# Summing the channel tiles of a layer norm on GpSimd ahead of TensorE's product

**Trace summary.** One profiled execution on the slowest core, in us unless ns is written; L12 is line 12 of the kernel. 1 busy time (PEld: TensorE's weight loads), 2 busy tenths in 40 slices (PEclk: granted clock), 3 DMA queues, 4 the chain that ended last, 5 costly groups with the idle time before them and its releaser, 6 DMA issues.

```text
span 268.8 us, 4379 instructions; the slowest of 8 cores (265.9 to 268.8 us)
## 1 busy us (share of the span) xinstructions
PE 254.3 (95%) x1685; PEld 234.6 (87%) x1685; DVE 221.4 (82%) x449; ACT 135.1 (50%) x200; POOL 20.5 (8%) x30
## 2 busy tenths in 40 slices
PE   6399999999999999999999999999999999998891
PEld 6288788999999999999999989988998997886681
DVE  1497976998899957896598799799897778989973
ACT  2597471772698531301304425425344188789843
POOL 3024340000000000000000000000000000022303
PEclk9689999999999999999999999999999999999999
DMA  5999523404510560264075058038029025999902
GB/s 87 329 311 342 223 80 92 145 2 154 168 71 1 160 203 30 79 174 142 0 215 179 0 146 246 0 105 287 0 86 282 24 74 143 316 308 329 288 34 78
DMA packets 11508, 39.87 MB, mean 148 GB/s; under 512 B 1248, under 2 KB 1504, under 8 KB 11488
## 3 DMA queue, kind: packets, MB, share of 16 engines
q1 hardware_dynamic: 11488, 39.60, 48.0%
HBM read 39.07 MB, written 0.52 MB: 147 GB/s over the span
## 4 chain that ended last, share of the span: by engine, by line
PE 73%; DVE 14%; DMA 7%; ACT 3%; issue 1%; SPq 0%; DVEq 0%; ACTq 0%
PE ps L720 13%; PE ps L692 11%; PE ps L691 11%; PE ps L690 11%; PE ps L886 5%; DMA w_raw<-w_tiles 4%; DVE h_lo L1056 4%; DMA x_in<-x_chunk 3%; PE ps L734 3%; PE ps L735 3%; PE ps L736 3%; PE ps L872 3%; DVE x_in L1066 2%; ACT x_in L447 2%; DVE x_in L1063 2%; DVE w_lo L1048 1%
## 5 line engine op out<-in xcount | busy, mean ns | idle before, releaser
L690 PE MATMUL ps<-h_hi,w_hi 128*128 128x346 f32 (+4 forms) x240 | 80.2, 334 | 0.1
L692 PE MATMUL ps<-h_hi,w_lo 128*128 128x346 f32 (+4 forms) x240 | 77.8, 324 | 0.0
L691 PE MATMUL ps<-h_lo,w_hi 128*128 128x346 f32 (+4 forms) x240 | 77.7, 324 | 0.0
L1048 DVE TENSOR_TENSOR w_lo<-w_raw,w_hi 128x1024 fp32r<-128x1024 f32 x42 | 50.7, 1230 | 8.4 <-ACT w_hi L430 8.4
L690 PEld LDWEIGHTS ps<-h_hi,w_hi 128*128 128x128 f32 x240 | 45.8, 191 | 2.0 <-issue 1.6
L692 PEld LDWEIGHTS ps<-h_hi,w_lo 128*128 128x128 f32 x240 | 45.8, 191 | 0.4
L691 PEld LDWEIGHTS ps<-h_lo,w_hi 128*128 128x128 f32 x240 | 45.9, 191 | 0.3
L430 ACT ACTIVATE w_hi<-w_raw 128x1024 fp32r<-128x1024 f32 x42 | 42.3, 1048 | 2.3 <-DMA w_raw<-w_tiles 2.2
L504 ACT ACTIVATE xs<-xr,prm 128x694 f32<-128x694 f32 (+1 forms) x16 | 13.1, 821 | 54.7 <-DVE xr L1088 54.7
L720 PE MATMUL ps<-h_own,w_raw 128*128 128x130 f32 (+2 forms) x288 | 37.3, 285 | 0.0
L720 PEld LDWEIGHTS ps<-h_own,w_raw 128*128 128x128 f32 x288 | 35.8, 190 | 0.0
(11 more groups left out here) (180 smaller groups left out, 349.9 us busy)
## 6 DMA issues: line engine op xcount, KB each, us to landing
w_raw<-w_tiles SPq DMA_DIRECT2D x60, 512.0 KB, 4.9
x_in<-x_chunk SPq DMA_DIRECT2D x2, 940.0 KB, 16.3
x_in<-x_chunk SPq DMA_DIRECT2D x2, 684.0 KB, 10.9
w_raw<-w_tiles SPq DMA_DIRECT2D x4, 256.0 KB, 9.0
more_raw<-w_tiles SPq DMA_DIRECT2D x2, 512.0 KB, 8.6
x_in<-x_chunk SPq DMA_DIRECT2D x2, 456.0 KB, 8.8
pg<-post_g SPq DMA_DIRECT2D x1, 512.0 KB, 7.4
x_tm<-x_own SPq DMA_DIRECT2D x1, 512.0 KB, 8.3
```

What stands on the lines that cost most here:

```text
L690: mm(dst, hi, h_hi[:, k, a:a + w], start=(k == 0), stop=False)
L691: mm(dst, hi, h_lo[:, k, a:a + w], start=False, stop=False)
L692: last = mm(dst, lo, h_hi[:, k, a:a + w], start=False, stop=(k == KD - 1))
L1048: eng.tensor_tensor(halves("lo", s), halves("raw", s), halves("hi", s).bitcast(F32), ALU.subtract).then_inc(wlo_dve, 1)
```

**Starting point.**

| what | before |
|---|---|
| time, median of 3 | 269.72 us (269.6 to 269.98) |
| the profiled execution's own time | 270.52 us |
| its span (slowest core) | 268.8 us |
| TensorE matmuls busy | 254.3 us, 95% |
| VectorE busy | 221.4 us, 82% |
| ScalarE busy | 135.1 us, 50% |
| GpSimd busy | 20.5 us, 8% |
| share of the chain that ended last | PE 73%, DVE 14%, DMA 7% |

**Computes.**

```python
u = c_a * jax.nn.sigmoid(c_g)
u = causal_dwconv(u, conf_conv_w, conf_conv_b)        # 31 taps
mu = jnp.mean(u, axis=-1, keepdims=True)              # over 512 channels
var = jnp.mean(jnp.square(u - mu), axis=-1, keepdims=True)
u = (u - mu) * lax.rsqrt(var + LN_EPS) * g + b
y_c = jax.nn.silu(u) * jax.nn.silu(c_z)
...
y = jnp.concatenate([y_a, y_b, y_c], axis=-1)
out = h + rmsnorm(y @ w_out)
```

**Change tried.** GpSimd waits for the convolution, adds the four channel tiles of `y_c` pairwise into a new buffer `csum` (one add of 256 columns and one of 128), and TensorE makes one product with it. The same is done in place with the squares in `csq`. `csum` takes the place of the convolution's input, as `csq` does.

```diff
+    csum = at("csum", U0, [P, N_C // 2, OWN])
...
+    csum_done, csqs_done = map(sem, ("csum_done", "csqs_done"))
...
 @block.gpsimd
+        def sum_tiles(src, dst, done):
+
+            eng.tensor_tensor(dst[:, 0:2, :], src[:, 0:2, :], src[:, 2:4, :], ALU.add).then_inc(done, 1)
+            eng.wait_ge(done, 1)
+            eng.tensor_tensor(dst[:, 0, :], dst[:, 0, :], dst[:, 1, :], ALU.add).then_inc(done, 1)
+
+        eng.wait_ge(cconv_done, N_C)
+        sum_tiles(y_c, csum, csum_done)
+        eng.wait_ge(csq_done, 1)
+        sum_tiles(csq, csq, csqs_done)
         split_until(0, OUT0 + 6)
         eng.wait_ge(ysq_done, 1)
         add_squares(0, 2, 2)
...
         def c_mean():
 
-            eng.wait_ge(cconv_done, N_C)
+            eng.wait_ge(csum_done, 2)
             eng.wait_ge(y_read, N_B - 2)
-            for i in range(N_C):
-                last = mm(ps[:, bY, 0:P], ones_c[:], y_c[:, i, :], start=(i == 0), stop=(i == N_C - 1))
-            last.then_inc(cmean_done, 1)
+            mm(ps[:, bY, 0:P], ones_c[:], csum[:, 0, :], start=True, stop=True).then_inc(cmean_done, 1)
 
         def c_var():
 
-            eng.wait_ge(csq_done, 1)
-            for i in range(N_C):
-                last = mm(ps[:, bY, 0:P], ones_c[:], csq[:, i, :], start=(i == 0), stop=(i == N_C - 1))
-            last.then_inc(cvar_done, 1)
+            eng.wait_ge(csqs_done, 2)
+            mm(ps[:, bY, 0:P], ones_c[:], csq[:, 0, :], start=True, stop=True).then_inc(cvar_done, 1)
```

**Effect.** Run time went down by 0.5%.

| what | before | after |
|---|---|---|
| median of the same six rounds | 270.08 us | 268.71 us |
| ratio after / before | | 0.995, 95% interval 0.9932 to 0.9968 |
| the profiled execution's own time | 270.52 us | 268.54 us |
| its span (slowest core) | 268.8 us | 266.8 us |
| GpSimd busy | 20.5 us, 30 instructions | 22.9 us, 34 instructions |

The ratio is a gain of 1.35 us on 269.72 us (interval 0.86 to 1.83 us). One of the six executions of before took 303.14 us in a disturbed state: the ratio leaves it out, the median of 270.08 us holds it, and the other five have a median of 269.98 us.

What follows compares the result with a forecast made beforehand. The prediction took TensorE, busy without a gap from the last conv tap to the first output tiles, as the bound. Of 1.34 us saved it kept 1.1: 269.72 - 1.1 = 268.6 us, range 267.9 to 269.7.

Steps and rivals of the forecast that it cites:

- TensorE loses 2 x 0.67 = 1.34 us: Mean and variance on TensorE: eight passes of 0.89 us each become two of about 0.22 us, saving 1.34 us.
- The sum for the mean is there about 0.7 us before TensorE wants it, that of the squares well ahead: GpSimd's sums: mean at 207.95 us, wanted at 208.6; squares at 217.5, or 219.1 if slow, wanted at about 219.2.
- The full DMA engines pass an earlier start on, but some of the gain may be lost on VectorE: Behind the statistics: the full DMA stream shifts as a whole, VectorE may lose some gain; 1.1 of 1.34 us kept.
- the 0.24 us for VectorE: Behind the statistics: the part of 1.34 us not kept in the 1.1 us, as VectorE is 9.66 of 10 us busy.
- The way to the other side: At the mean: slow adds, 3.0 us, make TensorE stand 1.0 us; variance's 0.67 us absorbed; about 270.0 us.
- GpSimd is idle there, so its work is free: Around both statistics: the added work goes to idle GpSimd; no wait expected at the variance, little at the mean.
- a slow kind of add: GpSimd's adds beside a busy VectorE: 1.81 us for 256 columns, 1.2 us for 128.

**Why the prediction was right.**

The prediction was 268.6 us, in a range of 267.9 to 269.7 us; measured were 268.71 us and a ratio of 0.995 (0.9932 to 0.9968). **The main cause of the gain is the work that TensorE no longer does on a path where it never waits:** eight records of products for each statistic became two, 0.89 us became 0.22 us, twice. With GpSimd's adds and the waits on them kept, and only the four products put back, the ratio to the kernel before was 0.9995 (0.9982 to 1.0008): nothing else in the change is worth anything that can be measured.

- *TensorE loses 2 x 0.67 = 1.34 us.* Right. Between two fixed groups of products around both statistics TensorE needed 22.79 us before and 21.45 us after. With the mean alone changed it needed 22.12 us and the ratio was 0.9976 (0.9963 to 0.9989), half of the gain.
- *The sum for the mean is there about 0.7 us before TensorE wants it, that of the squares well ahead.* Right: 0.67 us and 2.44 us. The pair of adds had been priced at 1.35 us from another pair in the kernel; from the end of the last tap (205.93 us) to the sum (207.28 us) it is 1.35 us, of which the pair took 1.27 us. At the variance 1.7 us were reckoned: the prediction moved TensorE's place 0.67 us forward and left the squares where they were, but they too came 0.67 us earlier against the first group of products.
- *The full DMA engines pass an earlier start on, but some of the gain may be lost on VectorE: 1.1 of 1.34 us are kept.* The first half is right, the 0.24 us for VectorE is mis-sized: the traces show no such loss. From the products behind the variance to the last output operation it (the tail of the kernel) took 38.11 us before and 38.12 us after on the slowest cores, and over all eight cores 37.36 to 38.18 us before and 37.36 to 38.19 us after. The ratio gives 1.35 us, but its interval, 0.86 to 1.83 us, holds 1.1 as well and can't tell the two apart. That the median came so near to 268.6 us is in part luck: the prediction subtracted its 1.1 us from 269.72 us, and in the rounds of the comparison the kernel before took 269.98 us, which hid the missing 0.24 us. The DMA engines are full in both kernels (1.02 of their time from 230 to 240 us after), yet the transfer on the chain starts where TensorE releases it and keeps its 10.27 us, so it ends as much earlier as it starts. The prediction took the 0.24 us off because VectorE was busy for 9.66 of 10 us there; no row showed that TensorE or the end waits longer for it.
- *The way to the other side: GpSimd's adds run slowly at the mean, 3.0 us for the pair, and TensorE stands for 1.0 us.* It did not happen, but its mechanism is real and the margin thin. With the 256-column add for the mean made three times, the third fell on VectorE's split of a weight tile (a subtraction of 1024 columns that reads two tiles in SBUF) and took 1.59 us and not 0.74; TensorE stood for 1.83 us and the kernel was slower than before, ratio 1.0017 (1.0002 to 1.0032). In the changed kernel the adds for the mean fall into 1.49 us in which VectorE waits for ScalarE. The Trainium skill, SBUF — State Buffer, section "SBUF: two separate sides", calls the port pair of VectorE and GpSimd an exclusive lock, held for a whole instruction, also by a VectorE operation with two SBUF inputs. By that rule the late add starts when the split ends, and the trace agrees to within 0.16 us: 209.77 us, its end, less 0.74 us is 209.03 us, and the split's record ends at 209.19 us.
- *GpSimd is idle there, so its work is free.* Right for TensorE: with one product and no adds at all the ratio was 0.9938 (0.992 to 0.9956) and TensorE's 21.45 us the same. It is not wholly free for VectorE, whose pair of weight splits took 2.60 us beside the adds of the squares and 2.36 us without. Nothing of this 0.24 us reaches the end on the cores with the shortest tails, 37.36 us with the adds and 37.35 us without; on the others, whose tails differ by up to 1.1 us, it is neither shown nor excluded.

**What to carry to other kernels.**

Where an engine is busy without a gap and the chain lies on it, the price of a piece is the length of its stretch in the chain. A transfer burst or a second engine further on did not discount it here, as the first engine releases them: look for a wait before taking anything off. Work handed to an idle engine costs nothing only while its result comes before the place in program order that wants it; compute that slack first, and with the slow duration of the operation if it could fall on a busy neighbour. Compare two traces between fixed points inside each, not by absolute times: here the cores were 0.65 us apart before the change began to act.

**What the runs showed of the hardware.**

GpSimd's float32 add of two SBUF tiles took 0.74 us for 256 columns and 0.46 us for 128 on every core, 2.2 ns for a column and 0.18 us beside. The Trainium skill, GPSIMD Engine Reference, section "Elementwise — side-by-side cycle accounting", states about 2.6 cycles for an element of such an operation, which at the 1.2 GHz that it uses for GpSimd is 2.17 ns, an estimate; the trace agrees with (0.738 - 0.459) / 128 = 2.18 ns.

An add that meets a split took longer by about a wait for it, and in other cases the split was the one that took longer. The kernel before shows both in one execution. On its slowest core a 256-column add that started at 235.54 us, within 0.01 us of a split, took 1.81 us, and the split 1.22 us:

```profile
235.55 1.22 DVE L1048 TENSOR_TENSOR w_lo<-w_raw,w_hi 128x1024 fp32r<-128x1024 f32 x1
```

On core 7 the same add, again within 0.01 us of the split, took 0.73 us, and the split 1.80 us:

```profile
234.31 0.73 POOL L393 TENSOR_TENSOR sq_b<-sq_b 128x256 f32<-128x256 f32 x1 [196.48 <-ACT sq_b L565]
234.32 1.80 DVE L1048 TENSOR_TENSOR w_lo<-w_raw,w_hi 128x1024 fp32r<-128x1024 f32 x1
```

So the 1.81 us that the prediction took for a slow kind of add is an add of 0.74 us and a wait. Where the two start so close, the records don't tell which goes first. Where they start apart, the earlier one kept its length: the split of the kernel with the add made three times, 0.22 us ahead of the last of the three, took 1.23 us. The 0.24 us that the adds cost VectorE in the changed kernel are of this kind too: the split that starts at 215.75 us, 0.08 us behind the add of 128 columns, takes 1.46 us and not 1.23 us.

```profile
215.75 1.46 DVE L1056 TENSOR_TENSOR w_lo<-w_raw,w_hi 128x1024 fp32r<-128x1024 f32 x1 [1.30 <-ACT w_hi L442]
```

The tail is not the same length in every execution. In the profiled one with the mean alone changed, the slowest core's chain held a weight transfer of 12.30 us where the slowest cores before and after the change have 10.27 us, TensorE had idle time from 240 to 245 us, and then its granted clock fell, to a mean between its two levels (1.2 and 2.4 GHz). Windows of that kernel:

```profile
240.00:245.00 5.00, 3.31 (x16) 2.26 (x17) 5.00 (x9) 4.63 (x10) 1.20 (x2) 0.99 0.99 336
245.00:250.00 5.00, 5.00 (x25) 4.59 (x24) 4.89 (x9) 4.47 (x7) 1.72 (x3) 0.66 0.73 231
```

And of the kernel before, slowest core, where the clock stayed up:

```profile
240.00:245.00 5.00, 4.05 (x23) 2.91 (x22) 4.30 (x7) 4.36 (x9) 0.98 (x2) 1.00 1.03 315
245.00:250.00 5.00, 4.60 (x29) 3.99 (x28) 4.90 (x9) 4.47 (x7) 1.71 (x3) 1.00 1.02 324
```

One core of one execution can thus hide a gain of 0.67 us (this execution took 270.26 us, the median of its kernel was 269.85 us), so a gain of this size is read from medians and from stretches within the traces, and not from one span.
